# Router of a mixture of experts: logits laid out by tokens, the first maximum by weights, and a second pair of one-hot matrices on VectorE

## The diff under test

The logits are computed with the tokens as the stationary operand, so that they come out with tokens on the partitions (48 small matmuls instead of 24 wide ones, a copy and two transposes). The first maximum of four values is found by weights 4, 3, 2, 1 and a maximum. The sum of the exponentials moves behind the choice. VectorE makes the one-hot matrices of the second pair, and the low part of unit 0 after the first pair's matrices. ScalarE calls Silu once after its exponentials.

```diff
--- before.py
+++ after.py
@@ -308,10 +308,10 @@
         rw = sb("rw", [P, KD, 20], F32, route)
         rwhi = sb("rwhi", [P, KD, 20], F32R, route)
         rwlo = sb("rwlo", [P, KD, 20], F32R, route)
-        rlogT = sb("rlogT", [20, T], F32, route)
         rbias = sb("rbias", [P, 20], F32, route)
         rlog = sb("rlog", [P, TT, 20], F32, route)
         rt = sb("rt", [P, TT, 64], F32, route)
+        falling = sb("falling", [P, 4], F32, route)
         pick = sb("pick", [P, 3, TT, EXPERTS], F32, route)
         before = sb("before", [P, P], F32, route)
         iota = sb("iota", [P, BATCH], F32, route)
@@ -341,6 +341,7 @@
         gated = mod[:, 2 * UNIT:2 * UNIT + D_EXPERT]
         hide = mod[:, 2 * UNIT + D_EXPERT:2 * UNIT + 2 * D_EXPERT]
         chosen = gated.rearrange("p (i s) -> p i s", i=TT)
+        chosen2 = hide.rearrange("p (i s) -> p i s", i=TT)
         ybuf = lnrow
         h2split = [m[:, :, :].rearrange("p k t -> p (k t)").rearrange("p (i d) -> p i d", i=TT) for m in (xThi, xTlo)]
 
@@ -406,7 +407,7 @@
             "ik_ps ik_mv ik_std ik_norm ikT_ps ikT qk_ss qk_std qk_norm qkT_ps qkT "
             "rel_ps rel sc0_ps sc1_ps relu0 relu1 lg0_ps lg1_ps lg0 lg1 exp0 exp1 lg_ps0 lg_ps1 "
             "pT0 pT1 av0_ps av1_ps araw att_sq att_ss att_std "
-            "rw_hi rw_split routeT_ps routeT route_ps rexp_in rexp rexp2_in rexp2 "
+            "rw_hi rw_split route_ps rexp_in rexp rexp2_in rexp2 "
             "tables_in h2_hi h2_lo picked rank_ps emap slots weighed oneh0 oneh "
             "hT_ps y_left y_right first_w final").split()}
         out_done = sem("out_done")
@@ -553,7 +554,6 @@
                 pool.dma_start(t["yd"][b * SLOTS:(b + 1) * SLOTS, :], ybuf[:, b % 2, :]).then_inc(stored[b % 2], 16)
 
             pool.wait_ge(ev["slots"], 1)
-            one_hot(1)
             one_hot(2)
             for b in range(BLOCKS):
                 if b % 2 == 1 and b // 2 + 3 < BATCHES:
@@ -694,14 +694,12 @@
 
             pe.wait_ge(xTlo_done, 4 * N_H2 + 4)
             pe.wait_ge(ev["rw_split"], 1)
-            for k in range(KD):
-                for j, (w, xp) in enumerate(((rwhi, xThi), (rwhi, xTlo), (rwlo, xThi))):
-                    last = mm(ps[0:20, 4 * 512:4 * 512 + T], w[:, k, :], xp[:, k, :], start=k == 0 and j == 0,
-                              stop=k == KD - 1 and j == 2)
-            last.then_inc(ev["routeT_ps"], 1)
-            pe.wait_ge(ev["routeT"], 1)
             for i in range(TT):
-                last = nc.tensor.transpose(bank(5, i * 32, i * 32 + 20), rlogT[:, i * P:(i + 1) * P], eye[0:20, 0:20])
+                sl = slice(i * P, (i + 1) * P)
+                for k in range(KD):
+                    for j, (w, xp) in enumerate(((rwhi, xThi), (rwhi, xTlo), (rwlo, xThi))):
+                        last = mm(bank(5, i * 32, i * 32 + 20), xp[:, k, sl], w[:, k, :], start=k == 0 and j == 0,
+                                  stop=k == KD - 1 and j == 2)
             last.then_inc(ev["route_ps"], 1)
 
             pe.wait_ge(ev["picked"], 1)
@@ -719,7 +717,10 @@
                 n = min(BATCH, SLOTS * BLOCKS - BATCH * c)
                 q, pair, part = 8 * c + group, group // 2, group % 2
                 if group == 0:
-                    pe.wait_ge(ev["oneh" if c else "oneh0"], max(c, 1))
+                    if c < 2:
+                        pe.wait_ge(ev["oneh0"], c + 1)
+                    else:
+                        pe.wait_ge(ev["oneh"], c - 1)
                 if q == 1:
                     pe.wait_ge(ev["h2_lo"], 1)
                 if q >= 3:
@@ -907,8 +908,7 @@
                 act_fn(splits[p % SPLITS][0], raws[p % RAWS], ACT.Copy).then_inc(hi_done, 1)
 
             expert_hi(0)
-            act.wait_ge(ev["routeT_ps"], 1)
-            act_fn(rlogT[:, :], ps[0:20, 4 * 512:4 * 512 + T], ACT.Copy).then_inc(ev["routeT"], 1)
+            act.wait_ge(ev["route_ps"], 1)
             act_fn(h2split[0], cat[:, :, :], ACT.Copy).then_inc(ev["h2_hi"], 1)
             for p in range(1, SPLITS):
                 expert_hi(p)
@@ -916,6 +916,7 @@
             act_fn(rt[:, :, 8:12], rt[:, :, 8:12], ACT.Exp).then_inc(ev["rexp"], 1)
             act.wait_ge(ev["rexp2_in"], 1)
             act_fn(rt[:, :, 32:33], rt[:, :, 32:33], ACT.Exp).then_inc(ev["rexp2"], 1)
+            act_fn(spare[:, :], eps[:, 0:1], ACT.Silu)
 
             def freed(b, j):
 
@@ -1220,6 +1221,8 @@
                 square_stats(i)
             dve.drain()
             mean_squares("2")
+            for j in range(4):
+                v.memset(falling[:, j:j + 1], 4.0 - j)
             dve.wait_ge(ev["std2"], 1)
             refine(rstd[:, :, 0], std[:, :, 0], var[:, :, 0], newt[:, 0:TT])
             for i in range(TT):
@@ -1237,20 +1240,18 @@
                 v.tensor_tensor(splits[p % SPLITS][1], raws[p % RAWS], splits[p % SPLITS][0].bitcast(F32),
                                 ALU.subtract).then_inc(lo_done, 1)
 
-            expert_lo(0)
-
             def R(a, b):
                 return rt[:, :, a:b]
 
-            def first(eq, seen, dst):
-
-                v.memset(R(seen, seen + 1), 0.0)
-                v.tensor_copy(R(seen + 1, seen + 2), R(eq, eq + 1))
-                dve.drain()
-                for j in (2, 3):
-                    v.tensor_tensor(R(seen + j, seen + j + 1), R(seen + j - 1, seen + j), R(eq + j - 1, eq + j), ALU.max)
-                    dve.drain()
-                v.tensor_tensor(R(dst, dst + 4), R(eq, eq + 4), R(seen, seen + 4), ALU.is_gt)
+            def first(src, top, dst):
+
+
+                for i in range(TT):
+                    v.scalar_tensor_tensor(rt[:, i, 4:8], src[:, i], rt[:, i, top:top + 1], falling[:, :], ALU.is_equal, ALU.mult)
+                dve.drain()
+                v.tensor_reduce(R(12, 13), R(4, 8), AX_X, ALU.max)
+                dve.drain()
+                v.tensor_tensor(R(dst, dst + 4), R(4, 8), four(R(12, 13)), ALU.is_equal)
                 dve.drain()
 
             def four(ap):
@@ -1262,10 +1263,8 @@
             dve.drain()
             v.tensor_reduce(R(0, 1), rlog[:, :, 0:4], AX_X, ALU.max)
             dve.drain()
-            v.tensor_tensor(R(4, 8), rlog[:, :, 0:4], four(R(0, 1)), ALU.is_equal)
             v.tensor_tensor(R(8, 12), rlog[:, :, 0:4], four(R(0, 1)), ALU.subtract).then_inc(ev["rexp_in"], 1)
-            dve.drain()
-            first(4, 12, 16)
+            first(rlog[:, :, 0:4], 0, 16)
             el = rlog[:, :, 4:20].rearrange("p i (g j) -> p i g j", j=4)
             tmp = R(36, 52).rearrange("p i (g j) -> p i g j", j=4)
             v.tensor_tensor(tmp, el, R(16, 20).unsqueeze(3).to_broadcast([P, TT, 4, 4]), ALU.mult)
@@ -1274,19 +1273,13 @@
             dve.drain()
             v.tensor_reduce(R(1, 2), R(20, 24), AX_X, ALU.max)
             dve.drain()
-            v.tensor_tensor(R(4, 8), R(20, 24), four(R(1, 2)), ALU.is_equal)
-            dve.drain()
-            first(4, 12, 24)
-            v.tensor_scalar(R(52, 56), R(24, 28), -1.0e38, None, ALU.mult)
-            dve.drain()
-            v.tensor_tensor(R(20, 24), R(20, 24), R(52, 56), ALU.add)
+            first(R(20, 24), 1, 24)
+            v.scalar_tensor_tensor(R(20, 24), R(24, 28), -1.0e38, R(20, 24), ALU.mult, ALU.add)
             dve.drain()
             v.tensor_reduce(R(2, 3), R(20, 24), AX_X, ALU.max)
             dve.drain()
             v.tensor_tensor(R(32, 33), R(2, 3), R(1, 2), ALU.subtract).then_inc(ev["rexp2_in"], 1)
-            v.tensor_tensor(R(4, 8), R(20, 24), four(R(2, 3)), ALU.is_equal)
-            dve.drain()
-            first(4, 12, 28)
+            first(R(20, 24), 2, 28)
 
             def product_of(dst, which):
 
@@ -1294,8 +1287,6 @@
                 v.tensor_tensor(dst.rearrange("p i (g j) -> p i g j", j=4), R(16, 20).unsqueeze(3).to_broadcast([P, TT, 4, 4]),
                                 R(which, which + 4).unsqueeze(2).to_broadcast([P, TT, 4, 4]), ALU.mult)
 
-            dve.wait_ge(ev["rexp"], 1)
-            v.tensor_reduce(R(3, 4), R(8, 12), AX_X, ALU.add)
             product_of(pick[:, 0], 24)
             product_of(pick[:, 1], 28)
             dve.drain()
@@ -1325,13 +1316,28 @@
                 v.tensor_reduce(slot[:, :, j:j + 1], pick[:, j], AX_X, ALU.add)
             v.tensor_scalar(emap[:, :], emap_f[:, :], -1.0, None, ALU.add).then_inc(ev["emap"], 1)
             dve.drain()
+
+            def first_one_hot(c):
+
+
+                for i in range(TT):
+                    v.tensor_scalar(chosen[:, i], iota[:, :], float(BATCH * c), slot[:, i, 0:1], ALU.add, ALU.is_equal)
+                dve.drain()
+                if c:
+                    for i in range(TT):
+                        v.tensor_scalar(chosen2[:, i], iota[:, :], float(BATCH * c), slot[:, i, 1:2], ALU.add, ALU.is_equal)
+                    dve.drain()
+                for i in range(TT):
+                    if c:
+                        ins = v.tensor_tensor(oneh[:, c, i, :], chosen[:, i], chosen2[:, i], ALU.add)
```

(17 more changed lines are left out.)

## What the kernel has to compute

```python
def _hier_moe(h, w_rg, b_rg, w_re, b_re, w1, w3, w2):
    B, S, D = h.shape                       # 1, 256, 1024
    hf = h.reshape(B * S, D)
    g_logits = (hf @ w_rg + b_rg).astype(jnp.float32)          # 4 groups
    p_group = jax.nn.softmax(g_logits, axis=-1)
    g_top = jnp.argmax(g_logits, axis=-1)
    gate_g = jnp.take_along_axis(p_group, g_top[:, None], axis=-1)
    e_logits = (hf @ w_re + b_re).astype(jnp.float32).reshape(-1, N_GROUPS, EXPERTS_PER_GROUP)
    e_in = jnp.take_along_axis(e_logits, g_top[:, None, None], axis=1)[:, 0]
    top_v, top_j = lax.top_k(e_in, TOP_K_EXPERTS)              # 2 of 4
    w_sel = jax.nn.softmax(top_v, axis=-1) * gate_g
    e_id = g_top[:, None] * EXPERTS_PER_GROUP + top_j
    combine = jnp.einsum('nk,nke->ne', w_sel,
                         jax.nn.one_hot(e_id, N_EXPERTS, dtype=jnp.float32)).astype(h.dtype)
    y = jnp.zeros_like(hf)
    for e in range(N_EXPERTS):                                 # 16, inner width 512
        he = jax.nn.silu(hf @ w1[e]) * (hf @ w3[e])
        y = y + combine[:, e:e + 1] * (he @ w2[e])
    return y.reshape(B, S, D)
```

## Where the time went without the edit

| | before |
|---|---|
| median of 3 runs | 2021.34 us (2020.21 to 2021.43) |
| profiled execution: its time, its span | 2021.75 us, 2019.9 us |
| busy: TensorE, its weight loads | 1861.3 us (92%), 1711.5 us (85%) |
| busy: VectorE, ScalarE, GpSimd | 1382.7 us (68%), 949.7 us (47%), 163.0 us (8%) |
| chain that ended last: TensorE, VectorE | 86%, 5% |

### Its profile

The page is one execution under the profiler, slowest core; times in us unless marked ns, Lnnn a source line. Parts: engine busy times, 40 slices in busy tenths (PEclk is TensorE's granted clock), DMA queues, the critical chain, the costliest instruction groups (busy, mean ns, idle before and its releaser), DMA issues.

```text
span 2019.9 us, 31325 instructions
## 1 busy us (share of the span) xinstructions
PE 1861.3 (92%) x12399; PEld 1711.5 (85%) x12399; DVE 1382.7 (68%) x1400; ACT 949.7 (47%) x858; POOL 163.0 (8%) x153
## 2 busy tenths in 40 slices
PE   7999899998999899989999899969995679999995
PEld 7999799997999799979999799959974468888884
DVE  6444686766766644468685776684884578888885
ACT  4444456433444444446653344434342247777773
POOL 1000000000000000000000000010000043423401
PEclk9999899998999899989999999979985879999998
DMA  6555455654766455545555487643420269999993
GB/s 237 186 186 185 147 188 174 241 174 147 285 247 245 139 184 185 187 145 184 191 217 182 145 290 249 248 137 105 146 85 2 70 244 349 368 365 353 367 367 136
DMA packets 61909, 418.16 MB, mean 207 GB/s; under 512 B 7312, under 2 KB 7680, under 8 KB 13952
## 3 DMA queue, kind: packets, MB, share of 16 engines
q1 hardware_dynamic: 51392, 369.19, 50.8%
q0 software_dynamic: 10416, 47.79, 6.7%
q10 hardware_dynamic: 16, 0.01, 0.0%
HBM read 405.94 MB, written 11.02 MB: 206 GB/s over the span
## 4 chain that ended last, share of the span: by engine, by line
PE 86%; DVE 5%; issue 4%; DVEq 2%; ACT 1%; POOL 1%; DMA 1%; POOLq 1%; ACTq 0%
PE ps L1490 16%; PE ps L1491 16%; PE ps L1492 16%; PE ps L1517 4%; PE ps L1518 4%; PE ps L1521 4%; PE ps L747 3%; PE ps L746 3%; PE ps L748 3%; PE ps L775 2%; PE ps L730 2%; PE ps L776 2%; PE ps L777 2%; PE ps L1503 1%; PE ps L1504 1%
## 5 line engine op out<-in xcount | busy, mean ns | idle before, releaser
L1775 DVE TENSOR_TENSOR wlo<-raw,whi 128x2048 fp32r<-128x2048 f32 x236 | 538.2, 2291 | 356.7 <-ACT whi L1624 353.9
L1490 PE MATMUL ps<-xThi,whi 128*128 128x256 f32 x2400 | 686.8, 286 | 10.7 <-DVE xTlo L1786 7.9
L1491 PE MATMUL ps<-xTlo,whi 128*128 128x256 f32 x2400 | 685.1, 285 | 0.0
L1492 PE MATMUL ps<-xThi,wlo 128*128 128x256 f32 x2400 | 684.8, 285 | 0.0
L1624 ACT ACTIVATE whi<-raw 128x2048 fp32r<-128x2048 f32 x236 | 450.0, 1911 | 379.3 <-PE ps L1492 270.9
L1490 PEld LDWEIGHTS ps<-xThi,whi 128*128 128x128 f32 x2400 | 467.0, 195 | 15.2 <-issue 11.3
L1491 PEld LDWEIGHTS ps<-xTlo,whi 128*128 128x128 f32 x2400 | 466.9, 195 | 1.8 <-issue 0.2
L1492 PEld LDWEIGHTS ps<-xThi,wlo 128*128 128x128 f32 x2400 | 466.8, 194 | 0.0
L1237 DVE TENSOR_TENSOR wlo<-raw,whi 128x2048 fp32r<-128x2048 f32 x76 | 176.4, 2329 | 25.6 <-ACT whi L907 25.6
L907 ACT ACTIVATE whi<-raw 128x2048 fp32r<-128x2048 f32 x76 | 145.6, 1917 | 49.9 <-PE ps L748 27.4
L1518 PE MATMUL ps<-wlo,hhi 128*128 128x512 f32 x352 | 137.5, 391 | 0.0
(11 more groups left out here) (416 smaller groups left out, 2695.8 us busy)
## 6 DMA issues: line engine op xcount, KB each, us to landing
raw<-stream SPq DMA_DIRECT2D x236, 1024.0 KB, 4.9
raw<-experts SPq DMA_DIRECT2D x76, 1024.0 KB, 7.1
mod<-experts SPq DMA_DIRECT2D x38, 1024.0 KB, 6.5
adaraw<-ada POOLq DMA_DIRECT2D x24, 1024.0 KB, 5.2
yd<-lnrow POOLq DMA_DIRECT2D x19, 512.0 KB, 7.0
lnrow<-ln_g POOLq DMA_DIRECT2D x6, 512.0 KB, 5.0
lnrow<-ln_b POOLq DMA_DIRECT2D x6, 512.0 KB, 6.3
x_sb<-x SPq DMA_DIRECT2D x1, 1024.0 KB, 5.9
```

The source lines that it names most:

```text
L1490: nc.tensor.matmul(outs[tile], wh, xh[:, k, :], start=k == 0, stop=False)
L1491: nc.tensor.matmul(outs[tile], wh, xl[:, k, :], start=False, stop=False)
L1492: last = nc.tensor.matmul(outs[tile], wl, xh[:, k, :], start=False, stop=k == KD - 1)
L1775: v.tensor_tensor(wlo[:, slot, :], raw[:, slot, :], whi[:, slot, :].bitcast(F32), ALU.subtract).then_inc(lo_done, 1)
```

## On the chip

Change in run time: -0.13%.

The changed kernel took 2017.53 us (median of 20 runs, 2016.33 to 2022.29) against 2020.74 us of the kernel before measured beside it (20 runs, 2017.66 to 2023.25). The ratio is 0.9987, with a 95% interval of 0.9981 to 0.9993, so the kernel is 2.6 us faster (1.4 to 3.8), where 9.1 us were forecast.

The account below looks back on a forecast made before the run. TensorE, dense after the router, was taken as the bound. First gather 2.7 us earlier, 1.0 us charged for VectorE's work, 7.4 us saved at the second gather: -9.1 us, 2012.2 us, range 2008.5 to 2016.3.

Parts of the forecast that it names:

- The logits: Router: 48 small products at 0.11 us each, 5.2 us in all, with the bias 1.5 us later.
- the half clock: Router, way to a slower kernel (0.02): 48 small products at 1.2 GHz, 0.21 us each, 5 us more; about 2024.6 us.
- The addresses: Experts' products behind the first block: no term for moved tiles, change put at nothing.
- The rival: Experts' products, follow-up forecast: other engines' moved work slows them; 5.60 us runs and 2017.5 us stay; no chance given.
- The choice of experts: Behind the bias: 1.6 us from shorter rounds, 2.5 us from ScalarE's wait, 0.1 us from the sum; 4.2 us saved.
- VectorE's extra work amid the first gather: First gather: unit 0's residual (2.3 us) and second pair's matrices (2.1 us), partly hidden; 1.0 us charged.
- The second gather: First block of experts: 5.0 us wait for GpSimd's matrices and 2.4 us of slow clock both go, 7.4 us saved.

## Looking back

### Why the prediction was right in its direction and wrong in its size

Forecast was 9.1 us less, measured were 2.6 us less (ratio 0.9987, 0.9981 to 0.9993). The main cause of the small gain is two losses, 4.6 us in the router's logits and 3.1 us in the experts' products, which together ate 7.7 of some 11 us gained.

**The logits: the step that was mis-sized.** The prediction priced 48 products of 20 moving columns at 0.11 us each, 5.2 us in all, and the bias 1.5 us later. They took 8.3 us: the first 21 were 0.11 us apart, and then the granted clock fell from 1.00 to 0.50 (2.4 to 1.2 GHz) and the other 27 were 0.21 us apart, 2.7 us more. The bias came 8.35 us behind the first product instead of 3.76, so 4.6 us later, 3.1 us more than forecast: the half clock's 2.7 us, and the 0.4 us from the last small product's start to the bias (1610.84 to 1611.24 us), which the forecast put at nothing. With the old 24 wide products put into the changed kernel, the clock stayed at 1.00 through them and the kernel took 2012.41 us, ratio 0.9963 (0.9951 to 0.9975). The price of one product at full clock was right, 0.11 us; the weight loads followed each other without a gap in both stretches (busy 2.31 of 2.31 us and 5.50 of 5.50), so it is read as that of the 128-column load; no run varied the load alone. The Trainium skill, page "TensorE: Matmul & The Clock Gate", section "LDWEIGHTS (loading the stationary operand)", gives columns / 1.2 in ns, from which 107 ns for 128 columns is an estimate; the trace's 0.11 us at full clock agrees. At 1.2 GHz the trace has 0.21 us. The prediction had named the half clock as a danger, 5 us more if it held for all 48, but left it out of the sum.

**The addresses: the step that was missing.** The prediction treated everything behind the first block of experts as the same work and put its change at nothing, since no instruction of it changes. But one tile of 1,024 bytes per partition was dropped and a small one added, so the gathered tokens, the stationary operand of two thirds of the experts' products, moved from byte 196160 (64 past a multiple of 128) to 195168 (96 past). A run of 24 products (two weight units) went from a mean of 5.52 us to 5.60, a block of experts from 18.83 to 19.00 us, and from the second block to the end 3.1 us were lost, although TensorE waited there no longer than before (once, 1.5 us, in both traces). This is shown both ways: 32 unused bytes in front of these tiles in the kernel before made it slower (ratio 1.0020, 1.0011 to 1.0029), and 992 unused bytes in the changed kernel, which restore the addresses, gave 2015.22 us (0.9973, 0.9962 to 0.9984) and products like those before. The rival, that the products slowed because VectorE and ScalarE now work beside them at other moments, would have left 5.60 us there. The Trainium skill, page "SBUF — State Buffer", section "Operand start alignment", states as a rule of legality, not speed, that an operand must start at a multiple of its element size, 4 bytes here. All these addresses do, and the runs show that among such starts the speed still differs.

**The choice of experts: right within 0.3 us.** Forecast were 1.6 us for shorter rounds, 2.5 us for the wait behind ScalarE's exponential and 0.1 us for the sum, 4.2 us. From the bias to the choices it is 8.81 us before and 5.09 after, and 0.2 us more were gained up to the first gather: 3.9 us. The wait (2.5 us) is gone; the rounds gained about 1.2 us instead of 1.6.

**VectorE's extra work amid the first gather: charged too high.** 1.0 us was charged, 0.4 us was paid. From the first gather product to the first expert product 7.93 us passed instead of 7.56; TensorE stood 0.4 us for one of VectorE's copies of the gathered tokens.

**The second gather: right.** While it worked on the first block of experts, TensorE had waited for GpSimd's one-hot matrices of the second pair of blocks; VectorE makes them now. Forecast were 5.0 us of standing still and 2.4 us of half clock behind it, 7.4 us. From the first expert product to that of the second block 20.44 us became 13.17, 7.3 us less, and the clock stayed at 1.00. With only this piece given back to GpSimd the kernel took 2027.40 us, 8.5 us more than the changed one (by the ratios to the kernel before, 1.0029 against 0.9987), as TensorE then stood 7.6 us, longer than the 5.0 us of the kernel before.

With the measured terms the sum is +4.6 - 3.9 + 0.4 - 7.3 + 3.1 = -3.1 us, inside the interval of the measured gain (2.6 us, 1.4 to 3.8). With the old logits and the tiles at a multiple of 128 the rest of the change brought 12.4 us by the medians (2007.29 us against 2019.73 us beside it, ratio 0.9939, 0.9923 to 0.9956). Of these, 1.9 us go beyond what the addresses of before give, by the stretch from the second block of experts to the end (365.6 us against 367.5). That leaves 10.5 us for the choice, the extra work and the second gather, where the forecast's three terms make 10.6.

### What to carry to other kernels

When a diff adds or drops an on-chip tile, list the addresses of the operands in the dense loops before and after; 32 bytes in front of a stationary operand moved this kernel by 3 us with no instruction changed. Price a stream of small matmuls by its weight loads (0.11 us each here), and then once more at half clock (0.21 us), since TensorE was busy without a gap here and still granted 1.2 GHz. The hole ahead of the dense second gather cost its length and the half-clock microseconds behind it, 5.0 and 2.4 us. The first gather shows the other case: with the wide logit products put back, the clock rose 3.1 us into it instead of 5.7, and it still took 7.93 us to the first expert product, as TensorE then stood 1.4 us instead of 0.4 for a copy of VectorE's.

### What the runs showed of the hardware that was not expected

The spacing of products of 512 moving columns depended on the start of the stationary tiles, in three steps that repeated to 1 ns a run: a mean run of 24 took 5.46 us with `xsel_hi` at 195200 and 196224 (multiples of 128), 5.52 us at 196160 in two kernels (64 past), and 5.60 us at 195168 and 196192 (96 past) in four. The products with the stationary tile `hThi`, which starts at 183424 (a multiple of 128) in every kernel, kept a spacing of 0.227 us, that of the best case, in all eight traces. `xsel_lo` lies 16,384 bytes further and so always moved with it. A start 32 past was not tried, nor was a shift of one tile alone, nor one of the moving operand. The starts of a kind lie 1,024 bytes apart, so a longer period, such as 256 or 512 bytes, fits the runs as well. Why it is so stays open.

The granted clock fell 1.9 to 2.3 us into the small products in the traces of all four kernels that had them (the bias came 8.35 to 8.72 us behind the first product), and only 2.3 to 2.5 us behind the end of the last of the 24 wide products in the four that had those. In both forms TensorE had stood about 10 us, transposed for 4 us and stood 1.4 us more before. What in the small products made the clock fall is not shown.
